# The gated MLP's RMS norm, moved into the stages on either side of it

### Which function is being tuned?

```python
def rms_norm(x, g):
    xf = x.astype(jnp.float32)
    return (xf * lax.rsqrt(jnp.mean(xf * xf, axis=-1, keepdims=True) + RMS_EPS)).astype(x.dtype) * g

def conv_ffn(h, w_gate, w_up, conv_w, conv_b, w_down):
    a = h @ w_gate
    a = lax.conv_general_dilated(a, conv_w[:, None, :], window_strides=(1,),
                                 padding=[(CONV_WIDTH - 1, 0)],
                                 dimension_numbers=('NWC', 'WIO', 'NWC'),
                                 feature_group_count=a.shape[-1]) + conv_b
    return (jax.nn.gelu(a) * (h @ w_up)) @ w_down

def first_block(x, rel_bias, norm_mix, norm_ffn, w_in, ...):
    ...
        x = x + (gates * proj).sum(axis=2) @ w_out[l]
        x = x + conv_ffn(rms_norm(x, norm_ffn[l]), w_gate[l], w_up[l], conv_w[l], conv_b[l], w_down[l])
    return x
```

### What was edited?

The calls of `norm_model` and `split_tiles` go. In the residual product's stage ScalarE squares each tile of `xT` after its add, GpSimd sums the squares of tiles 0 to 6, and at the end TensorE sums over features, with the squares as the stationary side and one column of ones as the moving one, so that the sums come out by token, 128 x 4; root and reciprocal are taken on 128 x 4. In the MLP's first stage VectorE puts the 4 columns on diagonals of 128 x 128, TensorE spreads them over all partitions (`spread`, 128 x 512 in PSUM), and VectorE and ScalarE make the 8 normalised tiles and their high and low parts two buffers deep. The first output tile takes its four pieces in another order (gate and up of the lower half of the features, then of the upper half), and TensorE waits for four tiles before the first piece and for all eight before the third.

```diff
@@ -1036,6 +1036,7 @@
+        ffn_rstd = prog.sb(ctx, "ffn_rstd", [P, 3, TT])
         with ExitStack() as mixers:
             oT = prog.sb(mixers, "oT", [P, 3, 4, T])
             h = split_pair(prog, mixers)
@@ -1099,17 +1100,13 @@
                 ada = Modulation(prog, merged, cond, 0, ADA_MERGE, 2)
                 y = [prog.sb(merged, name, [P, DK, T], R32) for name in ("y_hi", "y_lo")]
                 merge_branches(prog, ring, at["merge"], h, oT, y, 3, ada)
-                residual_product(prog, ring, at["w_out"], y, xT, ada=ada)
+                residual_product(prog, ring, at["w_out"], y, xT, ada=ada, norm=(oT[:, 2, 0:3, :], ffn_rstd))
                 ada.finish(prog, mod, ada_small)
         with ExitStack() as ffn:
             h = split_pair(prog, ffn)
-            with ExitStack() as whole:
-                hT = prog.sb(whole, "hT_ffn", [P, DK, T])
-                norm_model(prog, xT, norm_ffn, hT)
-                split_tiles(prog, hT, *h)
             ada = Modulation(prog, ffn, cond, ADA_MERGE, ADA * LAYERS, 3)
             for part in range(2):
-                conv_ffn(prog, ring, at, part, h, xT, conv_w, conv_b, ada)
+                conv_ffn(prog, ring, at, part, h, xT, conv_w, conv_b, ada, ffn_rstd[:, 2, :], norm_ffn)
             ada.finish(prog, mod, ada_small)
         with prog.stage("none") as (block, s):
             @block.sync
@@ -1508,7 +1505,7 @@
                 rest_of_y(DK - 1)
 
 
-def residual_product(prog, ring, c0, y, xT, factor=None, ada=None):
+def residual_product(prog, ring, c0, y, xT, factor=None, ada=None, norm=None):
 
 
     nc = prog.nc
@@ -1519,13 +1516,33 @@
             w = ring.slot(c0 + m // 4, DK, 512)[:, :, (m % 4) * P:(m % 4 + 1) * P]
             pieces += [(c0 + m // 4, w[:, 0:4, :], False), (c0 + m // 4, w[:, 4:8, :], m % 4 == 3)]
         split = Split(prog, ctx, ring, pieces)
-        with prog.stage(*Split.SEMS, "added") as (block, s):
+        if norm:
+            totals = prog.ps(ctx, "totals", [P, 2, T])
+        with prog.stage(*Split.SEMS, "added", "squared", "gathered", "totals_ready", "mass_ready", "root_ready") as (block, s):
             @block.sync
             def _(sp):
                 ring.run_ahead(sp, c0 + 2)
 
+            if norm:
+                @block.gpsimd
+                def _(pool):
+                    squares, rstd = norm
+                    pool.wait_ge(s["squared"], 1)
+                    for m in range(1, DK - 1):
+                        pool.wait_ge(s["squared"], m + 1)
+                        if m >= 2:
+                            pool.wait_ge(s["gathered"], m - 1)
+                        pool.tensor_tensor(squares[:, 2, :], squares[:, 2, :], squares[:, m % 2, :],
+                                           ALU.add).then_inc(s["gathered"], 1)
+
             @block.tensor
             def _(pe):
+                def sum_squares(i, source):
+                    for t in range(TT):
+                        last = pe.matmul(totals[:, i, t:t + 1], source[:, t * P:(t + 1) * P], prog.ones[:, 0:1], start=True,
+                                         stop=True)
+                    last.then_inc(s["totals_ready"], 1)
+
                 for m in range(DK):
                     if m >= 4:
                         pe.wait_ge(s["added"], m - 3)
@@ -1533,13 +1550,33 @@
                         split.product(pe, s, 2 * m + half, banks[:, m % 4, :], *y, 4 * half, half == 0, half == 1)
                     if ada:
                         ada.sum_columns(pe, ADA_B + ADA_C * (m - 1))
+                if norm:
+                    pe.wait_ge(s["gathered"], DK - 2)
+                    sum_squares(0, norm[0][:, 2, :])
+                    pe.wait_ge(s["squared"], DK)
+                    sum_squares(1, norm[0][:, 1, :])
 
             @block.scalar
             def _(act):
+                def square(m):
+                    squares, rstd = norm
+                    act.wait_ge(s["added"], m + 1)
+                    if m >= 3:
+                        act.wait_ge(s["gathered"], m - 2)
+                    act.activation(squares[:, m % 2 if m else 2, :], xT[:, m, :], ACT.Square).then_inc(s["squared"], 1)
+
                 for i in range(2 * DK):
                     if ada and i % 2 == 0:
                         ada.load(act, ADA_B + ADA_C * (i // 2 - 1))
                     split.round(act, s, i)
+                    if norm and i % 2 == 1 and i >= 5:
+                        square((i - 5) // 2)
+                if norm:
+                    square(DK - 2)
+                    square(DK - 1)
+                    act.wait_ge(s["mass_ready"], 2)
+                    act.activation(norm[1][:, 1, :], norm[1][:, 0, :], ACT.Sqrt, bias=prog.eps[:, 0:1],
+                                   scale=1.0 / D).then_inc(s["root_ready"], 1)
 
             @block.vector
             def _(dve):
@@ -1557,9 +1594,18 @@
                     if ada:
                         ada.add_rows(dve, ADA_C)
                 add(DK - 1)
-
-
-def conv_ffn(prog, ring, at, part, h, xT, conv_w, conv_b, ada):
+                if norm:
+                    rstd = norm[1]
+                    dve.wait_ge(s["totals_ready"], 1)
+                    dve.tensor_copy(rstd[:, 0, :], totals[:, 0, 0:TT]).then_inc(s["mass_ready"], 1)
+                    dve.wait_ge(s["mass_ready"], 1)
+                    dve.wait_ge(s["totals_ready"], 2)
+                    dve.tensor_tensor(rstd[:, 0, :], rstd[:, 0, :], totals[:, 1, 0:TT], ALU.add).then_inc(s["mass_ready"], 1)
+                    dve.wait_ge(s["root_ready"], 1)
+                    dve.reciprocal(rstd[:, 2, :], rstd[:, 1, :])
+
+
+def conv_ffn(prog, ring, at, part, h, xT, conv_w, conv_b, ada, rstd, gain):
 
 
     nc = prog.nc
@@ -1575,37 +1621,55 @@
             gate_ps = prog.ps(up, "gate_ps", [P, 2, T])
             up_ps = prog.ps(up, "up_ps", [P, 2, T])
             c0 = at[f"ffn_{part}"]
+            opens = part == 0
+            if opens:
+                h_whole = prog.sb(up, "h_whole", [P, 2, T])
+                diagonal = prog.sb(up, "diagonal", [P, TT, P])
+                spread = prog.ps(up, "spread_rstd", [P, T])
+
+            def parts_of(m):
+
+                order = [(j, half) for j in range(2) for half in range(2)]
+                return [(0, 0), (1, 0), (0, 1), (1, 1)] if opens and m == 0 else order
 
             pieces = []
...
 
                 @block.tensor
                 def _(pe):
+                    if opens:
+                        for t in range(TT):
+                            pe.wait_ge(s["diagonal_ready"], t + 1)
+                            last = pe.matmul(spread[:, t * P:(t + 1) * P], prog.ones[:, :], diagonal[:, t, :], start=True,
+                                             stop=True)
+                        last.then_inc(s["spread_ready"], 1)
                     for m in range(FH):
-                        for j, bank in enumerate((gate_ps, up_ps)):
-                            if m >= 2:
+                        for i, (j, half) in enumerate(parts_of(m)):
+                            if m >= 2 and half == 0:
 
                                 pe.wait_ge(s["conv_ready"] if j == 0 else s["hid_ready"], m - 1)
-                            for half in range(2):
-                                split.product(pe, s, 4 * m + 2 * j + half, bank[:, m % 2, :], h_hi, h_lo, 4 * half,
-                                              half == 0, half == 1)
+                            if opens and m == 0:
+                                pe.wait_ge(s["h_split"], 4 * half + 4)
+                            split.product(pe, s, 4 * m + i, (gate_ps, up_ps)[j][:, m % 2, :], h_hi, h_lo, 4 * half,
+                                          half == 0, half == 1)
                         ada.sum_columns(pe, ada_up + ADA_D * (m - 1))
 
                 @block.scalar
                 def _(act):
                     def tap(m):
-                        act.wait_ge(s["piece_used"], 4 * m + 2)
+                        act.wait_ge(s["piece_used"], 4 * m + (3 if opens and m == 0 else 2))
                         if m >= 2:
                             act.wait_ge(s["hid_ready"], m - 1)
                         act.activation(taps[:, m % 2, :], gate_ps[:, m % 2, :], ACT.Copy,
@@ -1621,11 +1685,21 @@
                         act.copy(hid_hi[:, m, :], whole[:, m % 2, :]).then_inc(s["hid_rounded"], 1)
 
 
+                    def round_h(k):
+                        act.wait_ge(s["h_made"], k + 1)
+                        act.copy(h_hi[:, k, :], h_whole[:, k % 2, :]).then_inc(s["h_rounded"], 1)
+
                     ada.load(act, ada_up)
                     split.round(act, s, 0)
+                    if opens:
+                        for k in range(DK):
+                            round_h(k)
+                            if k == 3:
+                                split.round(act, s, 1)
                     for m in range(FH):
                         ada.load(act, ada_up + ADA_D * (m - 1))
```

(39 more changed lines are left out.)

### What does the profiler show before the change?

The page is one execution under the profiler, slowest core; times in us unless marked ns, Lnnn a source line. Parts: engine busy times, 40 slices in busy tenths (PEclk is TensorE's granted clock), DMA queues, the critical chain, the costliest instruction groups (busy, mean ns, idle before and its releaser), DMA issues. The chain is left out here.

```text
span 3614.1 us, 46622 instructions
## 1 busy us (share of the span) xinstructions
PE 3205.9 (89%) x14519; PEld 2063.3 (57%) x14520; DVE 1610.5 (45%) x4117; ACT 981.8 (27%) x2061; POOL 218.1 (6%) x212
## 2 busy tenths in 40 slices
PE   4999999997999898988999999969899899998995
PEld 2565567875777665875444444456577544444444
DVE  2364556655656446344233233254644533233235
ACT  2354543323323235322111111123532211111110
POOL 0000000000000000000111111100000011111111
PEclk9889899998999999998999999979999899999997
DMA  3301105663454310323999999853031389999985
GB/s 105 127 19 47 33 18 172 184 200 117 146 167 161 131 41 18 95 75 127 411 403 410 398 394 407 359 209 105 16 88 64 132 355 414 399 407 389 385 353 221
DMA packets 287703, 750.26 MB, mean 208 GB/s; under 512 B 25947, under 2 KB 167645, under 8 KB 231364
## 3 DMA queue, kind: packets, MB, share of 16 engines
q1 hardware_dynamic: 234564, 630.52, 45.8%
q0 software_dynamic: 27648, 67.51, 4.7%
q10 hardware_dynamic: 25344, 50.33, 4.2%
HBM read 722.76 MB, written 58.72 MB: 216 GB/s over the span
## 5 line engine op out<-in xcount | busy, mean ns | idle before, releaser
L2740 PE MATMUL up_ps<-experts,x_turned 128*64 128x512 f32 (+1 forms) x2256 | 695.4, 620 | 98.9 <-DMA experts<-in_w_up_dram 80.6
L2740 PEld LDWEIGHTS up_ps<-experts,x_turned 128*64 128x64 f32 (+1 forms) x2256 | 269.6, 160 | 453.2 <-issue 444.6
L263 DVE TENSOR_TENSOR pieces_lo<-weights,pieces_hi 128x512 fp32r<-128x512 f32 (+1 forms) x468 | 316.2, 684 | 456.9 <-ACT pieces_hi L257 456.0
L257 ACT CAST pieces_hi<-weights 128x512 fp32r<-128x512 f32 (+1 forms) x468 | 284.2, 614 | 581.8 <-PE gate_ps L275 166.1
L2764 PE MATMUL y_ps<-experts,hid_turned 128*64 128x512 f32 (+1 forms) x1128 | 345.7, 601 | 1.6 <-ACT hid_turned L2820 1.6
L2887 DVE TENSOR_TENSOR hid_seats<-up_ps,gated 128x256 f32<-128x256 f32 x94 | 57.4, 611 | 575.9 <-ACT gated L2813 575.9
L273 PE MATMUL gate_ps<-h_hi,pieces_hi 128*128 128x512 f32 x624 | 248.8, 399 | 31.9 <-DVE pieces_lo L263 31.9
L275 PE MATMUL gate_ps<-h_hi,pieces_lo 128*128 128x512 f32 x624 | 246.0, 394 | 0.0
L2813 ACT ACTIVATE gated<-up_ps 128x256 f32<-128x256 f32 x94 | 36.1, 384 | 772.2 <-PE up_ps L2740 772.2
L274 PE MATMUL gate_ps<-h_lo,pieces_hi 128*128 128x512 f32 x624 | 245.8, 394 | 0.0
L2764 PEld LDWEIGHTS y_ps<-experts,hid_turned 128*64 128x64 f32 (+1 forms) x1128 | 117.4, 154 | 222.3 <-issue 222.3
(11 more groups left out here) (443 smaller groups left out, 5058.8 us busy)
## 6 DMA issues: line engine op xcount, KB each, us to landing
experts<-in_w_gate_dram SPq DMA_DIRECT2D x141, 1024.0 KB, 8.6
experts<-in_w_up_dram SPq DMA_DIRECT2D x141, 1024.0 KB, 13.9
experts<-in_w_down_dram SPq DMA_DIRECT2D x141, 1024.0 KB, 16.6
ada_weights<-in_w_ada_dram ACTq DMA_DIRECT2D x48, 1024.0 KB, 5.2
rows_sb<-results SPq DMA_DIRECT2D x16, 2048.0 KB, 23.8
weights<-in_w_in_dram SPq DMA_DIRECT2D x57, 512.0 KB, 4.2
weights<-in_w_in_dram SPq DMA_DIRECT2D x12, 2048.0 KB, 10.5
weights<-in_w_out_dram SPq DMA_DIRECT2D x6, 2048.0 KB, 8.5
```

Source lines behind the costliest of these rows:

```text
L257: act.copy(self.like(view, self.hi[:, i % self.BUFFERS, :, :]), view).then_inc(s["hi_ready"], 1)
L263: dve.tensor_tensor(lo, view, hi.bitcast(F32), ALU.subtract).then_inc(s["lo_ready"], 1)
L2740: made = pe.matmul(up_ps[part, b, :].rearrange("p (h n) -> p h n", h=2), xT[:, b, k, part], experts.up(b + i)[:, :, k, :], start=(k == 0), ...
```

### How long did it take before?

| what | before |
|---|---|
| time, median of 3 runs | 3628.37 us (3624.2 to 3629.77) |
| span of the profiled execution | 3614.1 us (its own time is not on record) |
| TensorE matmuls busy over the span | 3205.9 us (89%) |
| VectorE, ScalarE, GpSimd busy | 1610.5, 981.8, 218.1 us |
| last matmul of the residual product starts | 811.90 us |
| modulation finish: 8 matmuls of one column; the add after them | 813.34 us, 1.02 us long; 814.40 us, 0.20 us long |
| reciprocal of the norm, 128x512 | 826.18 us, 3.35 us long |
| casts of the split, ScalarE, x8 | 835.24 us, 4.26 us long |
| first piece of the MLP: three casts; three rests | 842.60 us, 1.66 us long; 843.25 us, 1.90 us long |
| first gate matmul at the faster rate, 0.39 us | 847.98 us |
| first tap (ScalarE); first shifted sums (VectorE, x2) | 851.63 us, 0.69 us long; 852.35 us, 1.53 us long |

### What was predicted before the run?

One chain was taken to bound the kernel: residual product filling TensorE, then 31 us without weight products. Starting 16.4 us earlier, less some 2.4 us idle, gave net 14 us and 3614.5 us, range 3607 to 3621.5.

### What happened to the run time?

The kernel needs nearly the same time, 0.25% less.

| | before | changed |
|---|---|---|
| time, first timing (17 runs each) | 3624.09 us (3616.42 to 3633.44) | 3615.07 us (3607.81 to 3620.25) |
| ratio, first timing | | 0.9975 (95%: 0.9966 to 0.9984), 9.0 us |
| time, second timing (17 and 12 runs) | 3622.15 us | 3612.71 us |
| ratio, second timing | | 0.9970 (0.9961 to 0.9980), 11 us; 9.4 us between the medians |
| span of the profiled execution | 3614.1 us | 3611.4 us (its own time 3613.24 us) |

The kernel is faster by 0.25 to 0.30%. The span differs by only 2.7 us, so the spans of two single executions are a poor guide here; the stages must be compared.

A forecast was written before the change was run, and what follows sets the result against it.

The forecast's parts named there:

- room for the squares: Residual product: squares of tiles 0 to 6 go beside it, where ScalarE is busy 1.24 and VectorE 5.50 of 10 us.
- 16.4 us earlier: Start of the MLP: TensorE can begin near 827.6 instead of at 844.00, the first gate matmul before.
- The tail on the residual stage: After the last add at 813.02: one square, four column sums, table load, root and reciprocal of 128x4, ending near 815.5.
- The table load: End of the residual stage: loading the root's table takes 1.28 us, partly beside one square and four column sums.
- 2.4 us of idle TensorE: First output tile: the gate ends one piece later, so about 5.2 us of work stand behind one 2.7 us piece.
- The net of 14 us: Whole kernel: saving left from the 16.4 us earlier start after some 2.4 us of idle TensorE are given back.
- the give-back: First output tile of the MLP: some 2.4 us of the saving are lost again as idle TensorE.
- what is saved at the opening moves the end: Gap after the last residual add: nothing else fills its 31 us and later stages follow, so savings there move the end.

### Why the kernel came out faster, and where the prediction was off

The main cause is the shorter gap. Between the last add of the residual product and the first gate matmul TensorE had no weight product for 30.98 us; the changed kernel leaves 14.07. With only the squares, sums, root and reciprocal moved into the residual product, the gap was 21.82 us and the kernel 9 us faster (ratio 0.9975, 0.9963 to 0.9987); with only the scaling and splitting moved into the MLP, the gap was 26.07 us and the time was that of before (1.0003, 0.9994 to 1.0013). So most of the measured gain is in the sums by token beside the residual product; what the opening adds to them (9.5 us shorter with the sums alone, 11.0 and 13.7 with both, by the traces) is too small for the timings to show.

- The prediction said that ScalarE and VectorE had room for the squares. The stage took 48.93 us with them and 48.95 without, and 48.06 to 49.30 over four profiles with them and over three without.
- It put the MLP's first matmul 16.4 us earlier after the add; it was 16.9 us in the first profile and 16.5 in the second. The tail on the residual stage was 2.6 us. The table load in it (1.28 us) ended at 822.50, before the total of the sums at 822.57, and cost nothing. The Trainium skill, page "ScalarE: Activation LUTs", section "What ACT_TABLE_LOAD costs", puts such a load at about 1283 ns, and the trace agrees with 1.28 us. The drain of about 1380 ns that the section adds to it does not show here: the load began 0.02 us after the square (821.20 to 821.22) and the root 0.1 us after the load (822.60).
- It charged some 2.4 us of idle TensorE at the second output tile, because gate and up of the lower half go first and the gate ends a piece later. It was 2.20 us. With the usual order of pieces the wait was gone, the second tile started 2.2 us sooner than in a profile of the changed kernel in which the lower clock lasted as long (6 us), and the kernel had a ratio of 0.9951 (0.9934 to 0.9967) to before. By the traces the chosen order costs more than it saves; how much the time gains without it is not settled, since that interval touches those of the changed kernel.
- The net of 14 us was too large: 9.0 us in the first timing; in the second 9.4 us between the medians and 11 by the ratio. The term that was mis-sized within the stretch is the give-back. It counted the idle time and not what the clock does around it. From the last residual add to the MLP's last add the changed kernel was 13.7 us shorter than before in one profile and 11.0 in a second, so that 3.2 and 5.5 us were given back where 2.4 were charged: 2.2 us of wait in both, the rest mainly TensorE at the lower clock (granted 0.51, the level of 1.2 GHz). In the first profile TensorE ran at it for 3.90 us after the gap and kept the upper level (2.4 GHz) across the wait. In the second it ran at it for 6.06 us after the gap and fell to it again for 3.50 us after the same wait. At the lower clock a matmul follows the last after 0.43 us instead of 0.23. The Trainium skill, page "TensorE: Matmul & The Clock Gate", section "What's actually happening", says that one kernel starts with a number of matmuls at the lower clock that differs from run to run; after the gap these two profiles show the same (about 9 and 14).
- It also held that what is saved at the opening moves the end. Behind the MLP's last add, where both kernels do the same work, the two profiles of the changed kernel took 3.5 us longer than that of the kernel before (2381.9 and 2382.0 against 2378.4 us), so that 10.2 and 7.5 us of the saving were left at the end, near the 9 us of the timings.
- The predicted time, 3614.5 us, lies within 1 us of the measured 3615.07 partly by two errors that cancel: the saving was 5 us smaller than forecast, and the median of the kernel before, 3628.37 us of 3 runs, came out at 3624.09 us of 17.

Whether the change causes the loss behind the MLP stays open. It was there in all four profiles of kernels that open the MLP in the new way (2381.9 to 2385.3 us) and in none of the three others (2377.2 to 2378.4). That it has no fixed place speaks against a fixed cost: one stretch of the second block took 137.9 us at a granted clock of 0.86 in one profile of the changed kernel and 130.6 us at 0.91 in the other, and both needed the same time to the end. No run separates the two.

The stages ahead of the change are another matter. The changed kernel's first profile reached the last residual add 7.5 us later than the kernel before, with a granted clock of 0.85 against 0.93 in attention; the five other profiles, of kernels with and without the change, had 0.81 to 0.84 there. A buffer set aside in the kernel before, at the changed kernel's addresses, changed nothing in the time (0.9998, 0.9987 to 1.0010). So that lateness is no cost of the change.

### What carries over to other kernels?

A reduction that stands between two stages full of matmuls is best taken along by idle engines in the first of them: here ScalarE and GpSimd squared and summed beside the matmuls without making the stage longer, and 21.8 us of gap were left of 31. When the next stage opens on half-made inputs, order its first pieces so that the engine that feeds the second tile isn't kept waiting, and charge a pause of TensorE with the microseconds at the lower clock that may follow it (3.9 and 6.1 us after the gap here, none or 3.5 after the wait of 2.2 us). Compare two profiles from a common landmark next to the change, not by their spans: the unchanged stages ahead differed by 7.5 us here.

### What did the hardware show that was not expected?

- A pause of 2.20 us in TensorE was followed by 3.50 us at half the clock (0.51) in one execution of the changed kernel; in another, and in the kernel with the new opening alone, the same pause left the clock up.
- In attention the same code was granted 0.93 in one execution and 0.81 to 0.85 in six others over the same 100 us, and the last residual add behind it came 4.3 to 10.5 us later in these six than in the first.
- GpSimd's sums of two 128x512 tiles took 1.28 to 1.29 us five times out of six, where a VectorE operation on such tiles took 0.69. The sixth, which ran while VectorE added up modulation rows (815.01 to 816.54 us in the first profile of the changed kernel), took 1.85 us, and it did so in all four profiles that have these sums. That the two engines' overlap is the cause was not tested.
